# A depthwise convolution's first taps: from TensorE diagonals to GpSimd products and sums

### What does this kernel compute?

```python
x = x + 0.5 * swiglu(rmsnorm(x, g1), w1g, w1u, w1d)
h = rmsnorm(x, gm)
z = h @ w_in + b_in
u = z[..., :C_CONV] * jax.nn.sigmoid(z[..., C_CONV:2 * C_CONV])        # C_CONV = 512
p_in = z[..., 2 * C_CONV:]
u_ext = jnp.concatenate([conv_prev.astype(u.dtype), u], axis=1)
c = depthwise_causal_conv(u_ext, w_dw, b_dw)                           # 31 taps per channel
c = jax.nn.silu(layernorm(c, ln_g, ln_b))
...
q = multiscale_pool(p_ext, pos0, w_pool, pool_scale)
x = x + jnp.concatenate([c, q], axis=-1) @ w_out + b_out
x = x + 0.5 * swiglu(rmsnorm(x, g2), w2g, w2u, w2d)
```

### What does the change do?

The diagonals of group 0 go: TensorE and ScalarE no longer have `conv(0)`, and one weight slot fewer is loaded. For chunks 0 and 1 VectorE does all 31 taps, the first as a tensor_scalar with the bias. For chunks 2 and 3 GpSimd does taps 0 to 7, each as a product into a temporary buffer and a sum onto the accumulator, one tap of both chunks after each of the weight loads for gate and up 1 to 8 of group 1; VectorE waits for the eighth before it adds taps 8 to 30. The temporary buffer lies over the layer norm's bfloat16 copies, which are made one tensor for it.

```diff
-CV = (1, 2)
+CV = (0, 2)
+
+GT = 8
...
+def first_tap(G, c):
+
+    return GT if (G, c // 2) == (0, 1) else 4 * CV[G]
...
+        lnb = sb("lnb", (128, 4 * 512), BF16)
+        cbf_t = [lnb[:, i * 512:(i + 1) * 512] for i in range(2)]
+        csq_t = [lnb[:, i * 512:(i + 1) * 512] for i in range(2, 4)]
+
+        gtmp = lnb[:, :].bitcast(F32)
...
-        conv_order = [(G, c, k) for G in range(2) for p in (0, 2) for k in range(4 * CV[G], CONV_W) for c in (p, p + 1)]
+        conv_order = [(G, c, k) for G in range(2) for p in (0, 2) for k in range(first_tap(G, p), CONV_W) for c in (p, p + 1)]
+        g_cv = sig("g_cv", [(c, k) for k in range(GT) for c in (2, 3)])
+        g_tm = sig("g_tm", [(c, k) for k in range(GT) for c in (2, 3)])
...
             for _, _, c, t in z_units(0):
                 unit(("z", 0, c, t), ("win", 0, c))
-            conv(0)
...
             for _, _, c, t in z_units(0):
                 z(0, c, t)
-            conv(0)
...
-                    if k == 4 * CV[G]:
+                    if (G, k) == (0, 0):
+                        e.wait_ge(pe_u.s, pe_u.at(z_units(0)[-1]))
+                        e.wait_ge(v_un.s, v_un.at(("z", 0, c, 1)))
+                        e.tensor_scalar(out=acc, in0=ubuf[:, c, 0:Np], scalar1=cc(C_WDW + c * CONV_W), scalar2=cc(C_BDW + c), op0=ALU.mult, op1=ALU.add).then_inc(v_cv.s, 1)
+                        continue
+                    if G == 0 and k == first_tap(0, c):
+
+                        e.wait_ge(g_cv.s, g_cv.at((c, k - 1)))
+                    elif k == 4 * CV[G]:
...
+            def taps(k):
+
+                for c in (2, 3):
+                    w = cc(C_WDW + c * CONV_W + k).broadcast_to([128, NP[0]])
+                    u = ubuf[:, c, k:k + NP[0]]
+                    acc = c32[0][:, c, 0:NP[0]]
+                    if (c, k) == (2, 0):
+                        e.wait_ge(pe_u.s, pe_u.at(z_units(0)[-1]))
+                        e.wait_ge(v_un.s, v_un.at(("z", 0, 3, 1)))
+                    else:
+
+                        e.wait_ge(g_cv.s, g_cv.at((2, k) if c == 3 else (3, k - 1)))
+                    e.tensor_tensor(out=gtmp if k else acc, in0=u, in1=w, op=ALU.mult).then_inc(g_tm.s, 1)
+                    e.wait_ge(g_tm.s, g_tm.at((c, k)))
+                    add = gtmp if k else cc(C_BDW + c).broadcast_to([128, NP[0]])
+                    e.tensor_tensor(out=acc, in0=acc, in1=add, op=ALU.add).then_inc(g_cv.s, 1)
...
             for j in range(1, JC):
                 cast_until(("gu", 0, 1, j))
+                if j - 1 < GT:
+                    taps(j - 1)
                 if j % 2 and j < 17:
                     add_bias(BLOCKS[0][j // 2])
```

More of the change, by code:

```diff
@@ L150, in cv_seq @@
 def cv_seq(G):
-    return [("c", G, c, t) for c in range(4) for t in range(len(TILES[G]))]
+    return [("c", G, c, t) for c in range(4) for t in range(len(TILES[G]))] if CV[G] else []
+def first_tap(G, c):
+    return GT if (G, c // 2) == (0, 1) else 4 * CV[G]
 def q_seq(G):
@@ L256, in build_program @@
         sg_t = [sb(f"sg{i}", (128, 512)) for i in range(NSG)]
-        cbf_t = [sb(f"cbf{i}", (128, 512), BF16)[:, :] for i in range(2)]
-        csq_t = [sb(f"csq{i}", (128, 512), BF16)[:, :] for i in range(2)]
+        lnb = sb("lnb", (128, 4 * 512), BF16)
+        cbf_t = [lnb[:, i * 512:(i + 1) * 512] for i in range(2)]
+        csq_t = [lnb[:, i * 512:(i + 1) * 512] for i in range(2, 4)]
+        gtmp = lnb[:, :].bitcast(F32)
         usext = sb("usext", (128, 4, NSS, CH + DSEQ), BF16)
```

### What did one profiled run look like?

One profiled execution on the slowest core, in us unless ns is written; L12 is line 12 of the kernel. 1 busy time (PEld: TensorE's weight loads), 2 busy tenths in 40 slices (PEclk: granted clock), 3 DMA queues, 4 the chain that ended last, 5 costly groups with the idle time before them and its releaser, 6 DMA issues.

```text
span 1200.4 us, 18867 instructions; the slowest of 8 cores (1193.9 to 1200.4 us)
## 1 busy us (share of the span) xinstructions
PE 1170.5 (98%) x6460; PEld 615.9 (51%) x6460; DVE 637.9 (53%) x787; ACT 401.0 (33%) x685; POOL 98.7 (8%) x178
## 2 busy tenths in 40 slices
PE   6999999999999999999999999999999999999997
PEld 4444444454466666444664444444444566666443
DVE  4133222221398899868387788898567322221232
ACT  6268411234413211152644313211456411111111
POOL 1100000010110110001100111111000100000000
PEclk8999999999999999999999999999999999999999
DMA  8999943379655654324975999667249984444221
GB/s 208 192 222 195 197 73 91 108 147 194 110 105 106 106 106 71 88 99 114 199 121 176 217 147 143 108 107 129 90 129 237 252 148 72 72 72 72 80 94 47
DMA packets 44650, 157.31 MB, mean 131 GB/s; under 512 B 5760, under 2 KB 6912, under 8 KB 44528
## 3 DMA queue, kind: packets, MB, share of 16 engines
q0 software_dynamic: 25136, 90.68, 46.3%
q1 hardware_dynamic: 13200, 43.71, 12.1%
q10 hardware_dynamic: 6224, 21.71, 4.6%
HBM read 211.60 MB, written 36.37 MB: 207 GB/s over the span
## 4 chain that ended last, share of the span: by engine, by line
PE 91%; DMA 4%; ACT 2%; issue 2%; DVE 1%; SPq 0%; ACTq 0%; DVEq 0%; POOLq 0%
PE psg L480 30%; PE psu L485 30%; PE psd L518 26%; PE psd L562 2%; DMA sb_stg<-xp 1%; PE pst L574 1%; PE psd L539 1%; DMA sb_stg<-xr 1%; DMA xr<-sb_stg 1%; DMA sb_w<-wgu 1%; ACT sb_xn L719 0%; PE psd L582 0%; DVE sb_stg L932 0%; ACT sb_xa L774 0%; PE psg L593 0%
## 5 line engine op out<-in xcount | busy, mean ns | idle before, releaser
L518 PE MATMUL psd<-sb_w,sb_h 128*128 128x512 bf16 (+1 forms) x1496 | 326.2, 379 | 0.0
L908 DVE TENSOR_TENSOR sb_h<-psu,sb_sg 128x368 bf16<-128x368 f32 (+1 forms) x220 | 132.0, 600 | 268.8 <-PE psu L485 253.7
L684 ACT ACTIVATE sb_sg<-psg 128x368 f32<-128x368 f32 (+1 forms) x220 | 115.6, 525 | 414.0 <-PE psg L480 413.8
L518 PEld LDWEIGHTS psd<-sb_w,sb_h 128*128 128x128 bf16 (+1 forms) x1496 | 147.6, 99 | 171.7
L480 PE MATMUL psg<-sb_xb,sb_w 128*128 128x368 bf16 x1200 | 211.5, 319 | 0.3 <-ACT sb_sg L693 0.3
L485 PE MATMUL psu<-sb_xb,sb_w 128*128 128x368 bf16 x1200 | 211.5, 319 | 0.0
L480 PE MATMUL psg<-sb_xa,sb_w 128*128 128x512 bf16 x800 | 189.9, 380 | 5.8 <-ACT sb_xa L727 4.5
L485 PE MATMUL psu<-sb_xa,sb_w 128*128 128x512 bf16 x800 | 189.8, 380 | 0.0
L719 ACT ACTIVATE sb_xn<-sb_stg 128x1024 bf16<-128x1024 f32 (+1 forms) x68 | 71.7, 1055 | 268.2 <-DVE sb_stg L932 261.0
L485 PEld LDWEIGHTS psu<-sb_xb,sb_w 128*128 128x128 bf16 x1200 | 117.4, 98 | 69.6
L480 PEld LDWEIGHTS psg<-sb_xb,sb_w 128*128 128x128 bf16 x1200 | 117.1, 98 | 70.3 <-issue 0.7
(11 more groups left out here) (101 smaller groups left out, 570.1 us busy)
## 6 DMA issues: line engine op xcount, KB each, us to landing
sb_w<-wgu POOLq DMA_DIRECT2D x88, 512.0 KB, 14.1
sb_w<-wd POOLq DMA_DIRECT2D x44, 512.0 KB, 5.2
xr<-sb_stg ACTq DMA_DIRECT2D x32, 512.0 KB, 4.5
sb_stg<-xr SPq DMA_DIRECT2D x32, 512.0 KB, 6.2
sb_stg<-xp SPq DMA_DIRECT2D x30, 512.0 KB, 10.0
xr<-bout POOLq DMA_DIRECT2D x16, 512.0 KB, 8.3
sb_w<-win POOLq DMA_DIRECT2D x12, 512.0 KB, 17.0
yp<-sb_stg SPq DMA_DIRECT2D x8, 512.0 KB, 2.6
```

Of the source, the lines that this page charges most:

```text
L518: ins = e.matmul(psd[DNO[x] % 2][0:rows, :], lhsT=h[:, j, c0:c0 + rows], rhs=flat_w(n0, flat), start=(j == 0), stop=(j == JC - 1))
L684: e.activation(out=dst[:, 0:N], in_=psg[UNIT_NO[u] % 2][:, 0:N], func=AF.Silu).then_inc(a_g.s, 1)
L908: e.tensor_tensor(out=h[:, j, c0:c0 + N], in0=psu[UNIT_NO[u] % 2][:, 0:N], in1=sg_t[k][:, 0:N], op=ALU.mult).then_inc(v_un.s, 1)
```

### How long did it take before?

| | |
|---|---|
| time, median of 3 runs | 1203.58 us (lowest 1203.35) |
| the profiled execution: its time, its span | 1202.07 us, 1200.4 us |
| spans of the 8 cores | 1193.9 to 1200.4 us |
| busy, of the span | TensorE 1170.5 us (98%), VectorE 637.9 us (53%), ScalarE 401.0 us (33%), GpSimd 98.7 us (8%) |
| chain that ended last | TensorE 91%, DMA 4%, ScalarE 2%, issue 2%, VectorE 1% |

### Faster or slower?

New time over old: 1.0324, so slower.

The changed kernel takes 1242.85 us (median of 4 runs) beside 1203.86 us for the kernel before: ratio 1.0324, interval [1.0304, 1.0344], so it is slower by 3.2%, or 39 us. One of the four runs of each kernel was in a slower state and the ratio leaves it out; a fourth run of the kernel before is why its median is not the 1203.58 us given above. The profiled execution has a span of 1241.1 us.

What follows compares the result with a forecast made beforehand. TensorE was taken to set the pace, with VectorE nearly full beside it. Of 41 to 82 us, 17 to 58 are left after overlap and idle time; less 7.4 us, 10 to 51 us slower: 1240 us, range 1195 to 1260.

Steps and rivals of the forecast that it cites:

- TensorE sets the pace, and VectorE has hardly any room beside it.: In gate and up of group 1, TensorE is busy for all 20 us, VectorE for 18.35 of 20 us.
- The two engines can't run such operations together.: In gate and up of group 1, GpSimd operations reading SBUF and VectorE's two-SBUF-operand taps exclude each other; assumed, without size.
- Each GpSimd operation takes between once and twice VectorE's 1.278 us, 41 to 82 us in all.: GpSimd's 32 added operations over 128x1024, beside gate and up of group 1, take 41 to 82 us from VectorE.
- Part of it is given back, 24 us: 14 for products from PSUM that run beside GpSimd, 10 for VectorE's idle share.: In gate and up of group 1, PSUM products (0.54 us for each of some 25 units) and 10 us idle offset the loss.
- 7.4 us are saved on TensorE.: Where gate and up of group 1 begin, removing TensorE's convolution, 24.7% of 30 us on the chain, saves 7.4 us.
- the point between 1214 and 1254 us: Whole kernel: 1240 us, taken in the upper half of 1214 to 1254 us, 10 to 51 us slower than before.

### Why was the prediction right?

It was forecast that the kernel ends slower, at 1240 us within 1195 to 1260; it takes 1242.85 us. The main cause is that GpSimd's 32 operations, which read SBUF, and VectorE's instructions with two operands in SBUF stop each other for whole instructions, while TensorE, in gate and up of group 1 where they run, has no reserve against a late VectorE. With the 32 operations taken out of the changed kernel it took 1193.99 us, so they cost 48.9 us; added to the old kernel at the same place they cost 46.2 us; added to it where VectorE has only products of a PSUM and an SBUF operand they cost nothing (ratio 0.9992), and these products took 541 to 543 ns with and without them.

Step by step:

- *TensorE sets the pace, and VectorE has hardly any room beside it.* Right. In gate and up of group 1 before the change, VectorE was busy for 18.35 of 20 us beside a TensorE that was busy for all 20. While GpSimd computed, VectorE was busy for 19.96 of 20 us and TensorE for 11.46 in the worst stretch, and TensorE waited for VectorE to free its PSUM pairs (32.8 us in 15 waits in all).
- *The two engines can't run such operations together.* This was assumed, with no row for it. It is now shown: VectorE's taps took 1590 ns in the mean, 1278 before, and a VectorE operation of 16 columns, 170 ns before, took 1.86 us and ended 0.03 us after GpSimd's instruction did. GpSimd stood still in its turn: its 32 operations took 87.9 us here and 68.0 us where nothing held them up. The Trainium skill's SBUF — State Buffer (Who interferes with whom) states it as an exclusive lock, for VectorE instructions with two SBUF inputs and GpSimd instructions that read SBUF and not for those that only write. The traces agree on both halves: with memsets in place of the reading operations the same taps took 1277 ns, as before the change, with GpSimd about as busy (17.98 and 17.59 of 20 us).
- *Each GpSimd operation takes between once and twice VectorE's 1.278 us, 41 to 82 us in all.* Right, in the upper half: 1900 and 2350 ns alone, 68.0 us for all 32.
- *Part of it is given back, 24 us: 14 for products from PSUM that run beside GpSimd, 10 for VectorE's idle share.* A little high. Against the changed kernel without GpSimd's taps VectorE was busy for 55.2 us longer (691.0 and 635.8 us), so by this estimate 12.8 of the 68.0 us ran beside other VectorE work, and the span grew by 48.7 us (1241.1 and 1192.4 us), so 6.5 us came out of VectorE's idle time: 19.3 us together, 12.8 for the forecast 14 and 6.5 for the forecast 10.
- *7.4 us are saved on TensorE.* About right. In the trace before, TensorE spends 7.6 us on the convolution (core 4, 309.55 to 317.15 us); the changed kernel without GpSimd's operations was 9.6 us faster than the kernel before, with an interval from 7.5 to 12.0. What the further 2 us are, if they are real, stays open.

Put together, 68.0 - 19.3 - 9.6 = 39.1 us. That this meets the measured 39.0 us is no further proof: the 19.3 are themselves what is left of the 68.0 when the spans are compared, so the sum had to come out. Of the forecast's closeness, 3 us, part is luck: the price of a GpSimd operation was known only to within a factor of two, and the point between 1214 and 1254 us was chosen on the one argument that GpSimd would be slower than VectorE. The point of 1240 us stands for 67.8 us of GpSimd operations, and no row said that so closely.

Other causes were weighed. The order of the changed convolution costs nothing (the changed kernel without GpSimd's operations was faster than the kernel before, and its gate and up of group 1 took as long, 159.0 and 158.8 us). Late weight loads from GpSimd's queue are a second cost that the prediction did not see: with 93 us of memsets in place of GpSimd's operations and no collision, TensorE ran gate and up at full pace and then waited 12.1 us for the down weights, and the kernel took 19.8 us more than without the memsets. In the changed kernel TensorE did not wait for a load in that stretch, so this cost is not part of the 39 us. TensorE's granted clock fell too: it was 0.83 in the stretch from 340 to 360 us, between its two levels of 1.2 and 2.4 GHz (0.50 and 1.00), where a wait of 4.83 us on VectorE stands ahead of eight matmuls in 2.36 us instead of 1.41. But VectorE was busy for 115.74 of the 116 us from 320 to 436, so a faster TensorE would have waited the longer. That is argued from the rows; no run held the clock up.

### What carries over to other kernels?

Before work goes to an idle GpSimd, look at what VectorE does at that moment: its instructions with two operands in SBUF, of 16 columns as of 1,024, and GpSimd's instructions that read SBUF stood still for each other here. So an offload beside a full VectorE added most of GpSimd's time to VectorE's (55 of 68 us) instead of taking any off. The same 32 operations were free in a stretch where VectorE read one operand from PSUM and was busy for 4.33 of 20 us. An engine that also issues the weight loads has a second budget: see how far ahead its loads are before putting work between them (93 us of memsets made them late here, at a price of 19.8 us).

### What did the runs show of the hardware that was not expected?

VectorE's copy of 16 columns (one SBUF operand, 168 ns in the kernel before) was held up as well, for 1.87 us (at 330.70) beside an instruction of GpSimd that reads SBUF, and also by memsets, which only write. With memsets in place of GpSimd's operations, two lines of VectorE's read so (durations in ns, min/median/max):

```profile
L1045 DVE COPY sb_ptail<-sb_h x8: 167/325/1030, 326.3 to 726.0; 128x16 f32<-128x16 f32 x8
```

```profile
L979 DVE SCALAR_TENSOR_TENSOR sb_xa<-sb_u,sb_consts,sb_xa x106: 1274/1277/1282, 315.1 to 536.0; 128x1024 f32<-128x1024 bf16 x106
```

So a write by GpSimd can hold up a VectorE copy, for up to 1030 ns, though none of the 106 taps with two operands was longer than 1282 ns. The Trainium skill's SBUF — State Buffer (Who interferes with whom) puts copies in another class, those that can enter a mode that takes both of VectorE's ports, in which they contend with GpSimd, and keeps the condition that GpSimd reads for the instructions with two SBUF inputs; these rows agree with it, but no run shows in which mode the copies ran. A copy of a single column was not held up: its four executions, each during one of these memsets, took 146 to 149 ns. Why it differs stays open.
